# Layer 0's beginning in four pieces of 512 features, with six column tiles summed in PSUM piece by piece

## The diff under test

The front of layer 0 goes in four pieces of 512 features. For each piece come eight modulation loads (each 128 partitions x 4 feature rows x 512 columns, 1 MB as before, in runs of 2 KB where they were 8 KB), a quarter of x, and a quarter of the weights of column tiles 0 to 5 of group 0. VectorE adds each load in four instructions of 512 columns where it was one of 2048. TensorE keeps the partial sums of the six tiles in six PSUM banks (EB), the small columns in a seventh (MB), and turns x through the eighth (XB), one feature tile at a time. ScalarE makes all of z and h_hi; VectorE makes h_lo of a piece among the loads of the next piece. The rope tables' reduction moves from GpSimd to VectorE, ahead of the modulation. In group 0 of layer 0 the eight compress products come after the six tiles, around tiles 6 and 7, and the two groups of layer 0 are written out, where they were a loop.

```diff
+EARLY = 6
+PIECE_K = KT // SMALL_HALVES
+PIECE_W = PIECE_K * P
+PIECE_LOADS = 1 + EARLY // 2
...
+        XB, EB = bank[4], [bank[0], bank[1], bank[2], bank[3], bank[5], bank[6]]
...
+            for i in range(4):
+                load_mod(i)
+            load_x(0)
+            for j in range(PIECE_LOADS):
+                load_piece(0, j)
+            for i in range(4, 8):
+                load_mod(i)
+            sp.dma_start(sm_all[:, :], small[0]).then_inc(S("small_in"), 16)
+            for piece in range(1, SMALL_HALVES):
+                load_x(piece)
+                for i in range(8):
+                    load_mod(8 * piece + i)
+                    if i in (2, 3, 6, 7):
+                        load_piece(piece, (2, 3, 6, 7).index(i))
...
+            def early_tile(piece, tile, i0=0, i1=PIECE_K):
+
+                j, a = 1 + tile // 2, tile % 2
+                if a == 0 and i0 == 0:
+                    pe.wait_ge(S("split_ready"), PIECE_LOADS * piece + j + 1)
+                for i in range(i0, i1):
+                    k, at = piece * PIECE_K + i, a * PIECE_W + i * P
+                    hi, lo = (w[:, j % 2, at:at + P] for w in (w_hi, w_lo))
+                    mm(EB[tile][:, :], hi, h_hi[:, k, :], start=(k == 0), stop=False)
+                    mm(EB[tile][:, :], hi, h_lo[:, k, :], start=False, stop=False)
+                    last = mm(EB[tile][:, :], lo, h_hi[:, k, :], start=False, stop=(k == KT - 1))
+                if a == 1 and i1 == PIECE_K:
+                    last.then_inc(S("split_used"), 1)
...
+            for piece in range(SMALL_HALVES):
+                early_small(piece)
+                if piece < SMALL_HALVES - 1:
+                    for tile in range(EARLY - 2):
+                        early_tile(piece, tile)
+
+                    reduce_piece(piece + 1)
+                    early_tile(piece, EARLY - 2)
+                    turn_x((piece + 1) * PIECE_K)
+                    early_tile(piece, EARLY - 1, 0, 2)
+                    turn_x((piece + 1) * PIECE_K + 1)
+                    early_tile(piece, EARLY - 1, 2, 4)
+                    for i in range(2, PIECE_K):
+                        turn_x((piece + 1) * PIECE_K + i)
+            early_tile(SMALL_HALVES - 1, 0)
+            early_tile(SMALL_HALVES - 1, 1)
+            small_turned(0)
+            early_tile(SMALL_HALVES - 1, 2)
...
+                    if early:
+                        pe.wait_ge(S("p_copied"), after("p_copied", 1))
+                        column_tile(0, split_of_group(0, 0) + 2 * EARLY, 0, 0, KT // 4)
+                        gate_sums(0, XB)
+                        column_tile(0, split_of_group(0, 0) + 2 * EARLY, 0, KT // 4, KT // 2)
+                        copied(EARLY - 1)
+                        pe.wait_ge(S("gc_ready"), 1)
+                        compress(0)
+                        compress(1)
+                        load_tile(6, KT // 2, KT)
...
+            for piece in range(SMALL_HALVES):
+                cols = slice(piece * PIECE_W, (piece + 1) * PIECE_W)
+                for i in range(8):
+                    part, j, load = 1 - i // 4, i % 4, 8 * piece + i
+                    sums = acc0[part][:, cols]
+                    dve.wait_ge(S(f"side_in{load % NS}"), (load // NS + 1) * 16)
+                    for a in range(4):
+                        made = stt(sums, mod_ring[:, load % NS, a * PIECE_W:(a + 1) * PIECE_W],
+                                   cact[:, 1, 4 * j + a:4 * j + a + 1], sums, M, Ad)
+                    made.then_inc(S("mod_used"), 1)
+                    if piece and 2 <= i < 6:
+                        split_h((piece - 1) * PIECE_K + i - 2)
                 sync().then_inc(S("mod_sum"), 1)
+            for k in range(KT - PIECE_K, KT):
+                split_h(k)
```

More of the change, by code:

```diff
@@ L331, in build, with zbuf @@
         v_raw = [A(14), A(15)]
+        early_dst = [v_raw[0], v_raw[1], kS, szq[1], kW, qT[1]]
+        def zbuf(k):
+            return raw[:, k % LOT, TAPS - 1:]
         rope_a, rope_b = A(16, 32), A(17, 32)
@@ L447, in _, with load_mod @@
                 .then_inc(S("const_in"), 16)
[L449 to L454, removed]
-            for l in range(layers):
[L457 to L461, removed]
+            def load_mod(i):
+                piece, part, j = i // 8, 1 - i % 8 // 4, i % 4
+                at = part * KT + j * 4
+                src = mod0[at:at + 4, :, piece * PIECE_W:(piece + 1) * PIECE_W].rearrange("a p n -> p a n")
+                sp.wait_ge(S("mod_used"), i + 1)
+                sp.dma_start(mod_ring[:, i % NS, :].rearrange("p (a n) -> p a n", a=4), src)\
+                    .then_inc(S(f"side_in{i % NS}"), 16)
@@ new lines, in load_x, with load_piece @@
+            def load_x(piece):
+                cols = slice(piece * PIECE_W, (piece + 1) * PIECE_W)
+                sp.dma_start(xres[:, :, cols], x[0].rearrange("(t p) n -> p t n", p=P)[:, :, cols]).then_inc(S("x_in"), 16)
+            def load_piece(piece, j):
+                sp.wait_ge(S(f"raw_free{j}"), piece + 1)
+                if j == 0:
+                    sp.dma_start(ring[:, 0, 0:4 * N_SMALL], small_cols[0, piece]).then_inc(S("slot_in0"), 16)
+                else:
+                    first, cols = STREAM[("C", 0, 0, 2 * (j - 1), 0)] + piece // 2, slice(piece % 2 * PIECE_W, (piece % 2 + 1) * PIECE_W)
+                    src = stream[first:first + 4].rearrange("(a b) p n -> b p a n", b=2)[0][:, :, cols]
+                    sp.dma_start(ring[:, j, :].rearrange("p (a n) -> p a n", a=2), src).then_inc(S(f"slot_in{j}"), 16)
@@ L463, in _ @@
+            for l in range(layers):
+                for i in range(SMALL_HALVES if l else 0):
                     sp.wait_ge(S(f"raw_free{i}"), HALVES_AT[l] // NS + 1)
@@ L483, in _ @@
                 for g in range(KVH):
+                    early = l == 0 and g == 0
                     for j, item in enumerate(ORDER_C):
+                        if early and j < 2 * EARLY:
+                            continue
                         load(at["group"] + g * at["group_len"] + j, ("C", l, g, *item[1:]))
[L486 to L492, removed]
+                        if early and j == 2 * EARLY:
+                            sp.wait_ge(S("mod_used"), after("mod_used", 2 * KT))
+                        if l and g == 0 and j == 7:
+                            sp.wait_ge(S("y_split"), l * MIX_T)
+                        ahead_of_j = [j - 3] if j >= 3 else []
+                        if early and j < 18:
+                            ahead_of_j = range(4 + 2 * (j - 12), min(6 + 2 * (j - 12), 15))
+                        for ahead in (*ahead_of_j, *([25, 26, 27] if j == 27 else [])):
                             for what in ORDER_SIDE[l][ahead]:
@@ L569, in _, with small_turned @@
             pe.wait_ge(S("const_in"), 48)
[L570 to L573, removed]
+            def small_turned(l):
+                pe.wait_ge(S("small_copied"), l + 1)
+                for t in range(TT):
+                    last = mm(MB[:, t * 32:t * 32 + N_SMALL], A(16, N_SMALL)[:, t * P:(t + 1) * P],
+                              ident[0:N_SMALL, 0:N_SMALL], start=True, stop=True)
+                last.then_inc(S("smallT_done"), 1)
@@ new lines, in gate_sums, with reduce_piece @@
+            def gate_sums(l, dst):
+                pe.wait_ge(S("g_ready"), l + 1)
+                g_all = coef[:, 0, :, :].rearrange("p t h -> p (t h)")
+                mm(dst[:, 0:24], C("cumul"), g_all, start=True, stop=True)
+                mm(dst[:, 24:48], ones, g_all, start=True, stop=True).then_inc(S("gc_done"), 1)
+            def reduce_piece(piece):
+                pe.wait_ge(S("mod_sum"), piece + 1)
+                if piece:
+                    pe.wait_ge(S("z_ready"), z_at(PIECE_K * piece - 1))
+                for part in range(2):
+                    for i in range(PIECE_K):
+                        at = (piece * PIECE_K + i) * P
+                        last = mm(XB[:, part * PIECE_K + i:part * PIECE_K + i + 1], acc0[part][:, at:at + P], ones[:, 0:1],
+                                  start=True, stop=True)
+                last.then_inc(S("mod_done"), 1)
@@ new lines, in turn_x, with early_small @@
+            def turn_x(k):
+                piece = k // PIECE_K
+                if k % PIECE_K:
+                    pe.wait_ge(S("z_ready"), z_at(k - 1))
+                else:
+                    pe.wait_ge(S("z_ready"), mods_at(piece))
+                    pe.wait_ge(S("x_in"), (piece + 1) * 16)
+                for t in range(TT):
+                    last = tr(XB[:, t * P:(t + 1) * P], xres[:, t, k * P:(k + 1) * P], ident)
+                last.then_inc(S("xT_done"), 1)
+            def early_small(piece):
+                pe.wait_ge(S("split_ready"), PIECE_LOADS * piece + 1)
+                for i in range(PIECE_K):
+                    k = piece * PIECE_K + i
+                    pe.wait_ge(S("h_ready"), k + 1)
```

(203 more changed lines are left out.)

88 lines of the change are left out of this document (27 added, 61 removed).

## What the kernel has to compute

```python
c_act = jax.nn.silu(c)
for l in range(DEPTH):                      # DEPTH = 2, x is 512 x 2048
    mod = c_act @ w_mod[l] + b_mod[l]       # w_mod[l] is 2048 x 6144
    shift, scale, gate = jnp.split(mod, 3, axis=-1)
    h = x * (1.0 + scale[:, None, :]) + shift[:, None, :]
    p = h @ w_in[l]                         # 2048 features contracted
    (nq, nkc, nvc, nks, nvs, nkw, nvw, ng, nz,
     gqkv, gb, ga, gz, sq, sk, sv, sz) = _split(p, IN_SPLITS)
    # NSA attention, gated delta rule and stick-breaking attention make y
    ...
    x = _layernorm(DEEPNORM_ALPHA * x + (1.0 + gate[:, None, :]) * y, ln_g[l], ln_b[l])
```

## Baseline

| what | value |
|---|---|
| time, median of 3 runs | 2674.69 us (2674.57 to 2679.04) |
| the profiled execution | 2679.07 us, its span 2677.3 us, mean granted clock 0.98 |
| TensorE busy (PE) | 2435.5 us, 91% of the span |
| VectorE busy (DVE) | 1323.8 us, 49% |
| GpSimd busy (POOL) | 1295.3 us, 48% |
| ScalarE busy (ACT) | 578.9 us, 22% |
| PE busy, 0 to 100 us | 6.96 us |
| PE busy, 100 to 140 us | 29.34 us |
| PE busy, 180 to 240 us | 60.00 us |

### Its profile

How to read it: one execution, slowest core, us unless ns; L and a number is a source line. 1 busy time by engine, 2 the same in 40 slices (tenths; PEclk the granted TensorE clock), 3 DMA queues, 4 the chain that set the end, 5 groups by cost and what they waited for, 6 DMA issues and landing times.

```text
span 2677.3 us, 39431 instructions
## 1 busy us (share of the span) xinstructions
PE 2435.5 (91%) x14272; PEld 1937.3 (72%) x14272; DVE 1323.8 (49%) x1956; ACT 578.9 (22%) x1124; POOL 1295.3 (48%) x1002
## 2 busy tenths in 40 slices
PE   1398899798999999999998989999899999999996
PEld 1276777676777777777875767777677777777785
DVE  8736644664555554565224264255555555233636
ACT  0211210122222222222023022022222222223101
POOL 8165347443444444555653643654344444455663
PEclk9999999998999999999998999999999999999998
DMA  9646317421111112444223531532111111222542
GB/s 351 267 175 214 128 53 257 153 104 48 64 64 64 64 59 91 167 165 170 101 68 141 208 112 57 198 128 72 56 64 64 64 62 58 72 71 77 168 134 95
DMA packets 84591, 316.24 MB, mean 118 GB/s; under 512 B 10886, under 2 KB 11142, under 8 KB 78758
## 3 DMA queue, kind: packets, MB, share of 16 engines
q1 hardware_dynamic: 76752, 295.51, 31.5%
q10 hardware_dynamic: 7644, 18.16, 2.0%
HBM read 303.92 MB, written 8.39 MB: 117 GB/s over the span
## 4 chain that ended last, share of the span: by engine, by line
PE 73%; DVE 17%; ACT 3%; issue 2%; DVEq 1%; DMA 1%; POOLq 1%; POOL 1%; ACTq 1%; SPq 0%
PE bank L550 15%; PE bank L552 14%; PE bank L551 14%; DVE arena L1392 9%; DVE acc L1392 5%; PE bank L923 4%; PE bank L924 4%; PE bank L925 4%; PE bank L530 3%; DVE tiny L1392 2%; ACT arena L953 2%; PE bank L722 2%; PE bank L523 1%; PE bank L693 1%; PE bank L714 1%
## 5 line engine op out<-in xcount | busy, mean ns | idle before, releaser
L1341 POOL CAST w_hi<-ring 128x1024 fp32r<-128x1024 f32 (+1 forms) x320 | 346.7, 1083 | 1285.5 <-PE bank L552 1048.7
L1345 POOL TENSOR_TENSOR w_lo<-ring,w_hi 128x512 fp32r<-128x512 f32 (+1 forms) x632 | 871.1, 1399 | 47.4 <-issue 0.9
L550 PE MATMUL bank<-h_hi,w_hi 128*128 128x512 f32 x2048 | 873.1, 426 | 7.7 <-POOLq L1347 4.4
L552 PE MATMUL bank<-h_hi,w_lo 128*128 128x512 f32 x2048 | 810.7, 396 | 0.0
L551 PE MATMUL bank<-h_lo,w_hi 128*128 128x512 f32 x2048 | 809.1, 395 | 0.0
L550 PEld LDWEIGHTS bank<-h_hi,w_hi 128*128 128x128 f32 x2048 | 391.6, 191 | 99.6 <-issue 21.2
L552 PEld LDWEIGHTS bank<-h_hi,w_lo 128*128 128x128 f32 x2048 | 389.9, 190 | 88.8
L551 PEld LDWEIGHTS bank<-h_lo,w_hi 128*128 128x128 f32 x2048 | 391.9, 191 | 74.3 <-issue 7.7
L953 ACT ACTIVATE arena<-bank 128x512 f32<-128x512 f32 (+4 forms) x348 | 164.7, 473 | 813.2 <-PE bank L552 252.8
L1392 DVE SCALAR_TENSOR_TENSOR acc<-yT,cact,acc 128x1024 f32<-128x1024 f32 (+1 forms) x112 | 191.9, 1714 | 52.7 <-DMA yT<-in_stream 31.0
L923 PE MATMUL bank<-w_hi,h_hi 128*128 128x512 f32 x448 | 176.3, 393 | 1.0 <-issue 1.0
(11 more groups left out here) (200 smaller groups left out, 2658.8 us busy)
## 6 DMA issues: line engine op xcount, KB each, us to landing
ring<-in_stream SPq DMA_DIRECT2D x352, 512.0 KB, 3.3
yT<-in_stream SPq DMA_DIRECT2D x128, 512.0 KB, 4.6
yT<-in_mod SPq DMA_DIRECT2D x32, 1024.0 KB, 7.1
arena<-in_x SPq DMA_DIRECT2D x1, 4096.0 KB, 16.6
arena<-in_x ACTq DMA_DIRECT2D x4, 1024.0 KB, 10.4
x_norm<-arena ACTq DMA_DIRECT2D x4, 1024.0 KB, 7.8
arena<-x_norm ACTq DMA_DIRECT2D x4, 1024.0 KB, 9.3
out<-arena SPq DMA_DIRECT2D x3, 1024.0 KB, 3.9
```

The lines of the kernel that those rows point to most:

```text
L550: mm(PJ[b][:, :], hi, h_hi[:, k, :], start=(k == 0), stop=False)
L552: last = mm(PJ[b][:, :], lo, h_hi[:, k, :], start=False, stop=(k == KT - 1))
L1341: pool.tensor_copy(w_hi[:, par, 0:w], ring[:, slot, 0:w])
L1345: pool.tensor_tensor(w_lo[:, par, at], ring[:, slot, at], w_hi[:, par, at].bitcast(F32), ALU.subtract)
```

## Expected

TensorE waits for the front, whose end VectorE's modulation sets, then its own column tiles set the pace. 48 + 12 + 8 - 42 + 5, minus 5 to 0, stated as 28 to 33 us less: 2643 us, range 2618 to 2664.

## On the chip

The kernel now needs 0.9% more time.

The changed kernel takes 2700.64 us (median of 4 runs, 2700.18 to 2703.63) against 2676.86 us before: ratio 1.009, 95% interval 1.0072 to 1.0107. The change costs about 24 us. The profiled execution took 2700.49 us with a span of 2698.5 us, 21.2 us over the span before. TensorE is busy for 91% of it, as before.

The account below looks back on a forecast made before the run.

Parts of the forecast that it names:

- 45 MB at 351 GB/s: Front of layer 0: bytes that must pass before the modulation ends, claimed to take some 125 us.
- about 142 us, instead of 100: End of the front's modulation: 6 + 14 + 96 + 11 + 15, 42 us later than before.
- 3.0 us on a load in four instructions: VectorE in the front: some 3.0 us for each of 32 modulation loads, where one took 2.4.
- 15 us on GpSimd beside it: Front: 15 us added to VectorE's time because GpSimd now splits weights beside it.
- three quarters of six tiles, some 48 us: Tiles 0 to 5: work moved under the modulation wait, about 48 us off TensorE's path.
- may hold TensorE some 5 us more: Behind the front: compress products, ropes and layer 1's modulation crowded into two tiles, VectorE holding TensorE some 5 us.
- 48 + 12 + 8 + 5: Gains: tiles 48, gates' chain and first weight splits 12, x and h already done 8, stall and slow clock gone 5.
- one way to slower: Front: short instructions over 1.1 us, loads 145 us or more, end past 180 us, about 2685 us; slower 0.06.
- 5 to 0 us of new waits: Behind the front: loss of 5 to 0 us subtracted from the summed gains.

## Afterwards

### Why the prediction was wrong

**The main cause.** The forecast was 2643 us, some 31 us faster; the kernel became 24 us slower, since the front's loads stand in one queue, in order, and weight loads that wait for TensorE and GpSimd stand ahead of the modulation loads on which TensorE in turn depends. With only the order of those loads changed, and all else kept, the kernel took 2676.08 us in place of 2700.64: 24.6 us, within noise the whole of what the change costs (23.8 us). The forecast counted the queue's bytes (45 MB at 351 GB/s, which is 128 us and not 125) and VectorE's time, but not what each entry of the queue waits for. Its step "about 142 us, instead of 100" for the end of the modulation is the one that failed: it ended at 184.7 us, and VectorE waited 35.7 us for loads on the way. What is left of the 58 us between forecast and result, some 33 us, is VectorE's own time and the stretch behind the early tiles, below.

**VectorE's own time in the front was also short.** The forecast put 3.0 us on a load in four instructions, and 15 us on GpSimd beside it. With the front's loads in the better order, the last sum still ends at 157.1 us, not at 142. An undisturbed instruction of 512 columns takes 0.75 us and starts 0.83 us after the one before it, so a load takes 3.3 us and 32 of them 106 us, where the forecast had 96; the single instruction of 2048 columns took 2.35 us and mostly started 2.55 us after the one before. The two lines that show it, of the changed kernel and of the kernel before:

```profile
61.33 3.23 DVE L1596 SCALAR_TENSOR_TENSOR arena<-yT,cact,arena 128x512 f32<-128x512 f32 x4
97.53 2.35 DVE L1392 SCALAR_TENSOR_TENSOR arena<-yT,cact,arena 128x2048 f32<-128x2048 f32 x1 [0.20 <-issue]
```

From the two steps the fixed part is 0.26 us an instruction ((4 x 0.83 - 2.55) / 3). The Trainium skill's "Vector Engine (DVE) Microarchitecture Reference" (5.2 Measured stream behaviour on trn2) has 75 ns of fixed cost an instruction and 1.04 ns a column. The durations agree on the column ((2.35 - 0.75) us over 1536 columns); on the fixed part they don't for this operation, and the measurement decides. GpSimd's splitting adds the rest: the mean of all 128 instructions, most of them undisturbed, is 0.92 us in the scale half and 0.89 in the shift half, so some 20 us in all over 0.75 us each, where the forecast had 15. The two misses, 10 and 5 us, are the 15 us between 142 and 157. In the changed kernel the means were 0.86 and 0.83 us, so of the 35.7 us of waits that the better order took away, some 8 came back as slower instructions.

**The gain of the early matmuls was sized about right, but what follows them was not.** The forecast said that three quarters of six tiles, some 48 us, leave TensorE's path, and that VectorE "may hold TensorE some 5 us more" behind them. From the end of the modulation to the end of tile 5 the kernel before took 117.0 us, 5.1 of them in the compress products, and the changed kernel, without the products, 33.6: 78 us less, where the forecast's terms for that stretch add up to 73 (48 + 12 + 8 + 5). From the end of tile 5 to the turn of the first head's compressed probabilities the kernel before took 38.7 us, with the eight compress products already done; the changed kernel took 67.5 us, and those products are only some 5 us of it. Tiles 2 to 5 used to cover a chain of small steps (blocks, compress products, ropes) and sixteen sums of layer 1's modulation. Now only tiles 6 and 7 stand beside them. Leaving the sums out takes 6.4 us from the kernel before the change, 10.7 us from the changed one and 13.5 us from the one with both changes of order: a trend towards less hidden, but the differences between these three are not clear of noise. Issuing tile 7's weights ahead of the side loads takes 2.3 us alone, not clear of noise either, and 4.5 us once the front's loads are in the better order. With both changes of order and the sums out, the stretch still takes 53.5 us (193.0 to 246.4), and TensorE waits 13 us of it (5.9, 3.7 and 3.4) for steps of that chain. How the remainder divides between the steps was not tried, so the cause of this second miss is in part open.

**The side.** The forecast named one way to slower, an instruction of over 1.1 us beside GpSimd with the front ending past 180 us. The front did end past 180 us, but by another way: the instructions took 0.83 to 0.86 us on average.

**The size in sum.** The forecast's terms add up to 31 us less, and with 5 to 0 us of new waits to 26 to 31, not the 28 to 33 that it states. So it had the first head about 31 us earlier; it came 29.7 us later. Of these 61 us some 42 are the end of the modulation (84 us later instead of 42), and some 24 the stretch behind tile 5 (67.5 us, where 38.7 and the products' 5 make 44), which the forecast had 0 to 5 us longer; the stretch between them gave 5 us more than forecast. Some 8 us were given back between the first head and the end, for which the cause stays open. With both changes of order the kernel is at 2671.62 us, 0.18% under before: the early matmuls do bring something, 3.5 us, about a ninth of the gain that was forecast.

### What to carry to other kernels

A queue of loads is a program that runs in order: for each entry ask what it waits for, and what stands behind it; bytes over bandwidth is only the floor. When work is moved under an earlier wait, look at what it had been covering where it stood: small steps of other engines come into the open, and the gain of the move is only what is left after them. Cutting long vector instructions into four pays a fixed part per piece, which two sizes of the same operation in a trace give directly.

### What the runs showed of the hardware

TensorE's granted clock stood lower in the changed front. In the changed kernel it was 0.63 in the stretch of 100 to 120 us, where TensorE was busy for 5.25 us, and 0.66 to 0.67 from 140 to 180 us, where it was busy for 9 to 14 us of each 20; before the change the stretch of 140 to 160 us alone, of those up to 240 us, was under 1.00, with 0.83. The three products of the small columns took 0.57 to 0.59 us on average where they had taken 0.40 to 0.44. In the stretch behind tile 5, after stops of 3.3 and 6.8 us, the first matmuls run at the lower level (1.2 GHz) too, 0.63 us where the later ones take 0.39. TensorE's busy time rose from 2435.5 to 2450.3 us with the same 14272 matmuls; how much of that lay on the path was not tried.

VectorE's instruction with two inputs in SBUF slows from 0.75 to between 1.36 and 1.61 us while GpSimd splits weights, and GpSimd's subtraction of 512 columns beside it from 1.29 to between 1.52 and 1.74 us (changed kernel, 30 to 170 us). The Trainium skill's "SBUF — State Buffer" (SBUF: two separate sides) has a port pair that one of the two engines locks for a whole instruction while the other waits; this trace agrees in kind.
